# A four-buffer ring in the output epilogue, and the next half's front work in another order

### Which function is being tuned?

```python
xm = rmsnorm(x, norm_w[l]) * (1.0 + sc_x) + sh_x      # "front work"
parts_x, (qx, kx, vx) = split_heads(xm @ w_in[l], rotary=True)
ret_x = bidir_retention(qx, kx, vx, lg[0], lg[1], s_f, s_b)
y_x = merge_branches(parts_x, ret_x, ...)             # (gated branches) @ w_out
x = x + g_x * y_x                                     # epilogue
return rmsnorm(x, final_norm_w)                       # epilogue
```

### What was edited?

The two `xn` buffers become a ring of four: `xn[0]`, `xn[1]`, `c1` and the two `h_sb` buffers, which are now one piece of memory (`c1` and `h_sb` are scratch of the convolution branch). The load of a pass is issued one pass ahead, the final scaling and store two passes behind instead of one. In the first half the front's load, squares, root and copy stand ahead of the pass's matmuls, for the next chunk, its transposes and scalings between the add and the squares of the pass. The statistics have four small buffers each; 1 KB moves from one memory area to another for them.

```diff
-        h_sb = [TM.get([128, 512], F32) for _ in range(2)]
+        h_sbF = TM.get([128, 1024], F32)
+        h_sb = [h_sbF[:, 0:512], h_sbF[:, 512:1024]]
...
-            def e_part1(jx):
-                i = jx % 2
+            ring = [xn[0], xn[1], c1, h_sbF]
+            ringn = [["xn0"], ["xn1"], ["c1"], ["h_sb0", "h_sb1"]]
+
+            def e_load(jx):
+                r = jx % 4
                 r0 = T0 + jx * 128
-                xnb = xn[i]
-                P.dma("sp", lambda e: e.dma_start(out=xnb, in_=x_d[r0:r0 + 128, :]), f"xn{i}", writes=[f"xn{i}"])
+                P.dma("sp", lambda e: e.dma_start(out=ring[r], in_=x_d[r0:r0 + 128, :]), f"xnr{r}", writes=ringn[r])
+
+            def e_mm(jx):
+                r = jx % 4
+                xnb = ring[r]
...
+            def e_stats(jx):
+                r = jx % 4
+                xnb = ring[r]
+                P.op("act", lambda e: e.activation(out=c0, in_=xnb, func=AF.Square, accum_out=sse[r]),
+                     reads=ringn[r], writes=["c0", f"sse{r}"])
...
+            fi = {}
+            e_load(0)
+            if sb == 0:
+                fi[0] = front_a(x_d[1024:1152, :], 128)
+                front_b(fi[0], 128, 0, xmT[:, :, 0:128], "xmT0")
             for jx in range(8):
-                e_part1(jx)
-                if sb == 0:
-                    stage0_chunk(1, jx)
-                if jx > 0:
-                    e_part2(jx - 1)
+                if jx + 1 < 8:
+                    e_load(jx + 1)
+                    if sb == 0:
+                        fi[jx + 1] = front_a(x_d[1024 + (jx + 1) * 128:1024 + (jx + 2) * 128, :], 128)
+                if jx >= 2:
+                    e_part2(jx - 2)
+                e_mm(jx)
+                if sb == 0 and jx + 1 < 8:
+                    front_b(fi[jx + 1], 128, 0, xmT[:, :, (jx + 1) * 128:(jx + 2) * 128], f"xmT{jx + 1}")
+                e_stats(jx)
+            e_part2(6)
             e_part2(7)
             if sb == 0:
                 stage0_halo(1)
```

More of the change, by code:

```diff
@@ L151, in build_program @@
         KB = 1024
-        CM = Bump("cm", 19 * KB)
+        CM = Bump("cm", 20 * KB)
         R1 = Bump("r1", 32 * KB)
         R2 = Bump("r2", 96 * KB)
-        TM = Bump("tm", 60 * KB)
+        TM = Bump("tm", 59 * KB)
         PS = [es.enter_context(nc.psum_tensor(f"P{i}", [128, 512], F32)) for i in range(8)]
@@ L184, in build_program @@
         xmTh = CM.get([128, 8, 2], BF16)
-        sse = [CM.get([128, 1], F32) for _ in range(2)]
-        mse = [CM.get([128, 1], F32) for _ in range(2)]
-        rse = [CM.get([128, 1], F32) for _ in range(2)]
+        sse = [CM.get([128, 1], F32) for _ in range(4)]
+        mse = [CM.get([128, 1], F32) for _ in range(4)]
+        rse = [CM.get([128, 1], F32) for _ in range(4)]
         diag = CM.get([128, 128], F32)
@@ L959, in build_program @@
             take_step()
-            def e_part1(jx):
-                i = jx % 2
+            ring = [xn[0], xn[1], c1, h_sbF]
+            ringn = [["xn0"], ["xn1"], ["c1"], ["h_sb0", "h_sb1"]]
+            def e_load(jx):
+                r = jx % 4
                 r0 = T0 + jx * 128
-                xnb = xn[i]
-                tA, tB = (tmpd[0], tmpd[1]) if i == 0 else (sig[0], sig[1])
-                tn = "tmpd" if i == 0 else "sig"
-                P.dma("sp", lambda e: e.dma_start(out=xnb, in_=x_d[r0:r0 + 128, :]), f"xn{i}", writes=[f"xn{i}"])
+                P.dma("sp", lambda e: e.dma_start(out=ring[r], in_=x_d[r0:r0 + 128, :]), f"xnr{r}", writes=ringn[r])
+            def e_mm(jx):
+                r = jx % 4
+                xnb = ring[r]
                 pa, pb_ = next_pair()
@@ L976, in e_part1 @@
                 P.op("pe", f_e, reads=MM + ["wo0", "wo1"], writes=[f"P{pa}", f"P{pb_}"])
+                tA, tB = (tmpd[0], tmpd[1]) if jx % 2 == 0 else (sig[0], sig[1])
+                tn = "tmpd" if jx % 2 == 0 else "sig"
                 def f_gy(e):
@@ L985, in f_add @@
                     return e.tensor_tensor(out=xnb[:, 512:1024], in0=xnb[:, 512:1024], in1=tB, op=ALU.add)
[L986 to L990, removed]
@@ L991, in e_part1 @@
-                P.op("pool", lambda e: e.tensor_tensor(out=rse[i], in0=mse[i], in1=neghalf[:, 0:1], op=ALU.pow),
-                     reads=[f"mse{i}", "neghalf"], writes=[f"rse{i}"])
+                P.op("pool", f_add, reads=ringn[r] + [f"{tn}0", f"{tn}1"], writes=ringn[r])
+            def e_stats(jx):
[3 more added lines that the diff above has]
+                     reads=ringn[r], writes=["c0", f"sse{r}"])
+                P.op("pool", lambda e: e.tensor_scalar(out=mse[r], in0=sse[r], scalar1=1.0 / D, scalar2=EPS, op0=ALU.mult, op1=ALU.add),
+                     reads=[f"sse{r}"], writes=[f"mse{r}"])
+                P.op("pool", lambda e: e.tensor_tensor(out=rse[r], in0=mse[r], in1=neghalf[:, 0:1], op=ALU.pow),
+                     reads=[f"mse{r}", "neghalf"], writes=[f"rse{r}"])
@@ L1001, in e_part2 @@
+                P.op("dve", lambda e: e.scalar_tensor_tensor(out=xnb, in0=xnb, scalar=rse[r], in1=fnwb, op0=ALU.mult, op1=ALU.mult),
+                     reads=ringn[r] + [f"rse{r}", "fnwb"], writes=ringn[r])
+                tok = P.dma("sp", lambda e: e.dma_start(out=out_d[r0:r0 + 128, :], in_=xnb), f"outr{r}", reads=ringn[r])
                 P.out_tokens.append(tok)
-            for jx in range(8):
-                e_part1(jx)
-                if sb == 0:
-                    stage0_chunk(1, jx)
-                if jx > 0:
-                    e_part2(jx - 1)
+            fi = {}
```

### Where does the old version spend its time?

How to read it: one execution, slowest core, us unless ns; L and a number is a source line. 1 busy time by engine, 2 the same in 40 slices (tenths; PEclk the granted TensorE clock), 3 DMA queues, 4 the chain that set the end, 5 groups by cost and what they waited for, 6 DMA issues and landing times.

```text
span 1331.6 us, 16962 instructions; the slowest of 8 cores (1311.6 to 1331.6 us)
## 1 busy us (share of the span) xinstructions
PE 942.1 (71%) x5368; PEld 471.6 (35%) x5368; DVE 572.3 (43%) x1642; ACT 436.8 (33%) x708; POOL 386.6 (29%) x470
## 2 busy tenths in 40 slices
PE   1067888989845552399979999333329997989981
PEld 1033444444434442144434444111114443434430
DVE  0347788888776762433321321122213342222133
ACT  0043444666657763322211321211212221122111
POOL 1123333332335552113111124321222211112444
PEclk9998999999955555599989999766659998999986
DMA  9952222222000009705627356522161652743723
GB/s 138 161 128 80 87 92 80 80 65 75 21 0 1 1 1 159 174 1 72 88 32 95 41 77 90 78 95 95 66 138 20 91 68 32 95 60 49 109 84 143
DMA packets 106983, 101.91 MB, mean 77 GB/s; under 512 B 3583, under 2 KB 96127, under 8 KB 106894
## 3 DMA queue, kind: packets, MB, share of 16 engines
q0 software_dynamic: 89440, 52.43, 29.8%
q1 hardware_dynamic: 17454, 48.38, 11.2%
HBM read 144.84 MB, written 8.39 MB: 115 GB/s over the span
## 4 chain that ended last, share of the span: by engine, by line
PE 49%; DMA 17%; DVE 16%; ACT 7%; POOL 5%; issue 5%; SPq 1%; DVEq 0%; POOLq 0%; ACTq 0%
PE P L801 36%; DMA cm<-x 6%; DMA r<-ada_w 3%; PE P L466 3%; DMA tm<-x 2%; ACT cm L387 2%; ACT cm L381 2%; DVE tm L565 2%; DVE tm L642 2%; DMA out<-tm 2%; PE P L397 2%; PE P L459 2%; DVE tm L539 1%; DVE tm L616 1%; DMA r<-w_in 1%
## 5 line engine op out<-in xcount | busy, mean ns | idle before, releaser
L801 PE MATMUL P<-r 128*128 128x512 bf16 x2304 | 514.0, 386 | 25.4 <-POOL r L903 15.1
L801 PEld LDWEIGHTS P<-r 128*128 128x128 bf16 x2304 | 226.8, 99 | 305.0 <-issue 46.2
L397 PE MATMUL P<-cm 128*128 128x128 bf16 x400 | 38.4, 253 | 183.7 <-ACT cm L387 178.3
L466 PE MATMUL P<-r,tm 128*128 128x512 bf16 x544 | 123.0, 379 | 0.0
L397 PEld LDWEIGHTS P<-cm 128*128 128x128 bf16 x400 | 29.8, 113 | 198.3 <-issue 196.8
L903 POOL TENSOR_TENSOR r<-tm 128x1024 bf16<-128x1024 f32 x16 | 37.5, 2345 | 195.9 <-DVE tm L873 172.2
L405 DVE TENSOR_SCALAR tm<-P,cm 128x128 bf16<-128x128 bf16 x272 | 71.6, 334 | 45.6 <-PE P L397 44.6
L381 ACT ACTIVATE cm<-cm 128x1024 bf16<-128x1024 f32 x50 | 52.7, 1054 | 93.3 <-DMA cm<-x 80.4
L974 PE MATMUL P<-r 128*128 128x512 bf16 x256 | 76.1, 468 | 10.2 <-DMA r<-w_out 4.3
L405 DVE TENSOR_SCALAR r<-P,cm 128x128 bf16<-128x128 bf16 x128 | 33.8, 337 | 113.9 <-PE P L397 113.9
L387 ACT ACTIVATE cm<-cm 128x1024 bf16<-128x1024 f32 x50 | 57.6, 1151 | 60.3 <-POOL cm L385 60.3
(11 more groups left out here) (136 smaller groups left out, 1267.9 us busy)
## 6 DMA issues: line engine op xcount, KB each, us to landing
r<-w_in POOLq DMA_DIRECT2D x56, 512.0 KB, 9.9
cm<-x SPq DMA_DIRECT2D x48, 512.0 KB, 4.2
tm<-x SPq DMA_DIRECT2D x16, 512.0 KB, 3.7
out<-tm SPq DMA_DIRECT2D x16, 512.0 KB, 2.6
r<-ada_w POOLq DMA_DIRECT2D x6, 1024.0 KB, 11.5
cm<-rope SPq DMA_DIRECT2D x34, 128.0 KB, 2.1
r<-w_in POOLq DMA_DIRECT2D x4, 1024.0 KB, 26.7
r<-w_a POOLq DMA_DIRECT2D x8, 512.0 KB, 5.7
```

The costliest lines, as they stand in the source:

```text
L397: ins = e.transpose(out=pb(ptp)[:, k * 128:k * 128 + np_], in_=xsb[0:np_, k * 128:(k + 1) * 128], identity=identb[0:np_, 0:np_])
L466: ins = e.matmul(pf(3 + hv), lhsT=xm_[:, k, :], rhs=wv[:, k, hv * 512:(hv + 1) * 512], start=(k == 0), stop=(k == 7))
L801: ins = e.matmul(pf(pbank)[:, 0:n_], lhsT=slab[:, k, c0_:c0_ + 128], rhs=rhs_fn(k), start=(k == 0), stop=(k == 7))
```

### How long did it take before?

| | before |
|---|---|
| time, median of 2 runs | 1328.87 us (1328.29 to 1329.45) |
| the profiled execution's own time | 1333.16 us |
| its span on the slowest core (core 7) | 1331.6 us |
| spans of the 8 cores | 1311.6 to 1331.6 us |
| first epilogue: first matmul with `w_out` to first matmul (L801) of the second half | 835.8 to 992.4 us |
| second epilogue: first matmul with `w_out` to the end | 1268.2 to 1331.6 us |
| busy share of the span: PE, DVE, ACT, POOL | 71%, 43%, 33%, 29% |

### What did the forecast say?

The prediction took chains of dependent steps across engines to bound the two epilogues, with no engine full. From 1328.9 us it took 74 off for the first epilogue and 8 for the second: about 1247 us, range 1236 to 1264.

### Faster or slower?

The kernel now needs 5.7% less time.

The changed kernel took 1254.06 us (median of 11 runs) against 1330.08 us before (median of 10); the ratio is 0.9434, 95% interval 0.9413 to 0.9454, so 5.7% faster. In some executions of either kernel the cores of one die show a lower granted clock than the others and the time is longer (up to 1306.89 us after and 1445.17 before); the ratio and its interval leave those out. The forecast was 1247 us, with 1236 to 1264 as its range. The profiled execution took 1249.49 us, with a span of 1248.0 us on core 6, its slowest core; the profiled one before had 1331.6 us on core 7.

A forecast was written before the change was run, and what follows sets the result against it.

The forecast's parts named there:

- no engine but chains across engines bound the epilogues: Both epilogues: no engine is full; chains of dependent steps across engines set the time, 18.45 us a pass in the first.
- the loop before held store, reload, add, front copy, transposes and matmuls: First epilogue before the change: these steps follow one another in every 128-token pass, 18.45 us, 6.59 from store to add.
- the loop through the matmuls: First epilogue: add to front copy 5.96 us, copy to first gate product 7.50, about 1.5 to the next add; 15.0 us.
- 15.0 us would be left over two passes: First epilogue after the change: the remaining chain links passes two apart, 15.0 us for two, so 7.5 us each.
- a loop through the queue of the loads: First epilogue: second loop of front load, front copy, scaling, store and next load, about as long as the first.
- the 8.3 that the prediction allowed: First epilogue: pass of 8.3 us taken instead of 7.5, for in-order coupling and the slow clock's matmuls.
- four buffers take store and reload out of the chain: First epilogue: with four buffers and the load one pass ahead, store and reload, 6.59 us to the add, leave the chain.
- the first add would end at 845 us: First epilogue: first add ends at about 845 us, eighth at 903, next stage's first matmul at about 919 instead of 992.4.
- 74 were forecast: First epilogue: the next stage's first matmul comes some 74 us earlier, at about 919 instead of 992.4 us.
- the second epilogue would be set by GpSimd at 5.8 us a pass: Second epilogue: GpSimd's order bounds it, 4.76 us add to add, 5.8 with the scaling beside every add.
- The term drawn from it, 8 us: Second epilogue: 8 us off, from 5.8 us a pass against the 7.3 averaged over eight passes, tail included once.
- The way to the other side: First epilogue: in-order queues couple everything within one pass, about 24 us; eight passes lose 44 us, time 1373; slower 0.02.

### Why was the prediction right, and where not?

The main cause of the 76 us: in the first epilogue two streams of work, the epilogue of one half and the normalisation ("front work") of the next, share the five engines' queues, each taken in program order, and before the change their waits closed a loop of 18.3 us in every 128-token pass. After it a loop nearly as long is left (17.24 us from one store in the chain to the next on the slowest core, 15.6 to 15.9 on five others), but it closes only every second pass, so a pass takes 7.54 us on average and the stage 76 us instead of 155. With all loads and stores in one queue it took all parts of the change together. With the four buffers, early load and late store but the front work at its old place, the stage took 137 us; with the front work moved ahead alone, 122 us; the two gains, 18 and 33 us, make 51 of the 79 that both give together. With everything but the store two passes behind (one instead), it took 112 us.

Point by point:

- That no engine but chains across engines bound the epilogues: right. The busy times of VectorE and ScalarE are nearly the same before and after (572 and 580 us, 437 and 436 us).
- That the loop before held store, reload, add, front copy, transposes and matmuls: the matmuls were not in it. The chain went from the front copy through the front's scalings and the final scaling to the next store (5.90 us), and the loop through the matmuls, which the prediction put at 15.0 us, ran beside it. So with the four buffers but the front work at its old place, the 6.59 us of store and reload were out of the chain and the pass fell by 3 us only, from 18.3 to 15.3: the loop through the matmuls now closed it, 14.69 us around.
- That 15.0 us would be left over two passes, 7.5 us each, and a loop through the queue of the loads of about the same length: right in the mechanism and nearly in size. That the mean came out at 7.54 us is in part luck: the first and the last distance of the adds were 5.8 us, and away from the ends a pass took 7.7 to 8.1 us, on the slowest core 8.4, about the 8.3 that the prediction allowed for coupling and for matmuls at the slow clock. The matmuls of a pass take 3.6 us in some passes (granted clock 1.00) and about 5 in others (0.55 to 0.67); what of the allowance is theirs was not measured.
- That four buffers take store and reload out of the chain: this step failed in part. No add waits for its reload any more; but the store stayed in the chain on all eight cores, because the reload waits for it at the head of SyncE's queue and the front's load stands behind the reload. What matters is how many passes lie between the two, and on which queue: with two buffers only, but the front loads through ScalarE's queue and issued earlier, the pass took 9.19 us and the stage 88, most of the gain. The prediction named that loop as the second of two; it is the one that the chains show.
- That the first add would end at 845 us, the eighth at 903 and the next half start at 919: on the slowest core they were 850.4, 904.9 and 919.7 us. A term was missing: the front work of the first chunk now stands ahead of the first matmul, and its root on GpSimd waits behind the issue of four weight loads (3.55 us); the time between TensorE's last matmul of the stage before and its first of this one grew by 5.8 us, from 3.96 to 9.75. The seven passes between the adds made up for it, with 54.5 us where 58 were allowed. So the end of the stage was met because two errors cancelled: on the median core 79 us off the stage and 4 us of later start, 75 us net where 74 were forecast.
- That the second epilogue would be set by GpSimd at 5.8 us a pass, with the scaling slowing the add: right in mechanism and price, 5.68 us. When the scaling was made to run between the adds, the add's second half fell from 2.25 to 1.26 us, the pass to 4.83 us and the stage from 57.9 to 51.7 us. The term drawn from it, 8 us, was mis-sized: 5.4 us. It set the new pass against 7.3 us, an average that held the tail of the stage, where the distance of the adds had been 6.62 us: (6.62 - 5.68) x 7 makes 6.6. Nor does 8 follow from 7.3, as 1.5 us over eight passes is 12, and the stage of 63.4 us over eight passes is 7.9.
- The way to the other side, in-order queues that close the chain within one pass: it is real, but not in this order of the work. The arrangements that bring it about took 14.7 to 16.0 us a pass away from the ends, less than the 24 feared, and still less than the 18.3 before. The 24 put the two loops one behind the other; they run side by side.

By the cores' medians the span went from 1321.3 to 1240.6 us, 80 us less (4 us later, 79 and 5 us shorter); on the time, which the slowest core sets, it was 76.

### What carries over to other kernels?

Where several streams share in-order queues, follow the chain around until it meets itself and count the passes that it spans: time per pass is its length over that count, and a deeper ring, an earlier load and a later store are worth something only where each of the loops gains a pass. A load that waits for nothing itself still waits for whatever stands ahead of it in its queue, so put the loads of one stream on another queue than the stores of the other, or issue the store a pass later. When a term is the difference of two passes, take both from the same kind of reading, and keep the ends of the stage out of them.

### What did the runs show of the hardware?

VectorE's scaling (two operands from SBUF, the core's on-chip memory, 128 x 1024) and GpSimd's adds block one another in turn: started 0.2 us after the first half of an add, the scaling took 2.14 us instead of 1.28, and the second half of the add, started behind it, 2.25 instead of 1.26; apart they took 1.28 and 1.26. VectorE's products, which read one operand from PSUM, TensorE's output memory, don't show this: in the kernel before, a product ran beside an add, and both kept their length:

```profile
1302.45 1.27 POOL L984 TENSOR_TENSOR tm<-tm 128x512 f32<-128x512 f32 x1 [1.73 <-DMA tm<-x]
...
1302.69 0.68 DVE L980 TENSOR_TENSOR tm<-P,tm 128x512 f32<-128x512 f32 x1
```

The Trainium skill says in "SBUF — State Buffer", § Who interferes with whom, that a VectorE instruction with two SBUF inputs contends with a GpSimd instruction that reads SBUF, and that the contention is an exclusive lock. The trace agrees: the scaling was 0.86 us longer and the second half 0.99, about what was left of the other when each started (1.06 and 1.12 us).

The front loads through ScalarE's queue instead of SyncE's, and with that issued earlier, shortened a stage by 34 us (122.0 to 87.8), though they moved the same bytes. The Trainium skill, in "DMA: Bandwidth & Descriptors", § Issuing engines are not separate DMA queues, says that issuing from several engines saves only the sequencer's time, which is usually small; here it also saved the time in which SyncE's queue held a load that depended on no store behind one that was not ready, and that was not small.
